# Recurrence maps in blocks of 64 keys by 64 queries on two column groups of TensorE

### Which function is being tuned?

```python
def step(S, xs):                       # forward; the backward one runs on flipped tensors
    qc, kc, vc, lfc = xs
    b = jnp.cumsum(lfc, axis=1)
    b_last = b[:, -1]
    o_inter = jnp.einsum('bthk,bhkv->bthv', qc * jnp.exp(b), S)
    decay = jnp.exp(jnp.where(tri, b[:, :, None] - b[:, None, :], -jnp.inf))
    scores = jnp.einsum('bthk,btshk,bshk->bhts', qc, decay, kc)
    o_intra = jnp.einsum('bhts,bshv->bthv', scores, vc)
    S_new = jnp.exp(b_last)[..., None] * S + jnp.einsum(
        'bshk,bshv->bhkv', kc * jnp.exp(b_last[:, None] - b), vc)
    return S_new, o_inter + o_intra
```

### Which lines change?

The diagonal and levels 0 to 5 lie wholly in the two 64x64 blocks on the diagonal of a 128x128 map. They are computed as two products per tile, 64 keys by 64 queries, where the second goes to PSUM partitions 64 to 127 (the second group of array columns) and to the same 64 PSUM columns as the first. `keep` reads and writes 64 columns per tile; the diagonal is a plain copy. After level 5 the own blocks of partitions 64 to 127 are moved to columns 64 to 127 of `maps`, once per group. Level 6 (keys of one half, queries of the other) is also two products of 64 by 64, and two plain copies. The mask holds six levels of 64 columns.

```diff
+BLOCK = 64
+INNER = BLOCK.bit_length() - 1
...
             def level(...)
+                h, n_q = 1 << lev, max(BLOCK, 1 << lev)
                 for j in range(J):
-                    cs = slice(j * P, (j + 1) * P)
-                    last = mm(turns.buf(name)[:, cs], k_level[:, cs], halves_of(b, QB, QF, lev, j * P, P))
+                    for r in range(P // BLOCK):
+                        at, side = j * P + r * BLOCK, r * BLOCK // h % 2
+                        if lev < INNER:
+                            queries = halves_of(b, QB, QF, lev, at, BLOCK)
+                        else:
+                            other = j * P + (r * BLOCK // h + 1 - 2 * side) * h
+                            queries = array(running[b], QB if side else QF)[:, other:other + h]
+                        last = mm(turns.buf(name)[r * BLOCK:(r + 1) * BLOCK, j * n_q:(j + 1) * n_q], k_level[:, at:at + BLOCK], queries)
                 turns.done(last)
...
             def diagonal(...)
                 for j in range(J):
-                    cs = slice(j * P, (j + 1) * P)
-                    last = mm(turns.buf("diag")[:, cs], k_both[:, cs], q_in(b)[:, cs])
+                    for r in range(P // BLOCK):
+                        cs = slice(j * P + r * BLOCK, j * P + (r + 1) * BLOCK)
+                        last = mm(turns.buf("diag")[r * BLOCK:(r + 1) * BLOCK, j * BLOCK:(j + 1) * BLOCK], k_both[:, cs], q_in(b)[:, cs])
                 turns.done(last)
...
             maps3 = q3(maps, J)
+            own_block = maps3[:, :, 0:BLOCK]
...
             def keep(lev, turns, name, turn):
                 turns.wait_filled(dve, name, turn)
                 dve.sem_inc(steps_apart, 1)
-                turns.release(V.copy_predicated(maps3, bc(mask3[:, lev, :], [J, P], 1), j3(turns.buf(name))), name)
+                h = max(1 << lev, BLOCK) if lev < NLEV else BLOCK
+                src = turns.buf(name)[:, 0:J * h].rearrange("p (j n) -> p j n", j=J)
+                if lev == NLEV:
+                    last = V.tensor_copy(own_block, src)
+                elif lev < INNER:
+                    last = V.copy_predicated(own_block, bc(mask3[:, lev, :], [J, BLOCK], 1), src)
+                else:
+                    for a in range(P // h):
+                        other = (a ^ 1) * h
+                        last = V.tensor_copy(maps3[a * h:(a + 1) * h, :, other:other + h], src[a * h:(a + 1) * h])
+                turns.release(last, name)
+
+            def own_blocks_in_place():
+                dve.drain()
+                for r in range(1, P // BLOCK):
+                    rs = slice(r * BLOCK, (r + 1) * BLOCK)
+                    V.tensor_copy(maps3[rs, :, rs], own_block[rs])
...
                     keep(lev, turns, f"lev{lev}", turn)
+                    if lev == INNER - 1:
+                        own_blocks_in_place()
                     join(b, lev)
```

More of the change, by code:

```diff
@@ L73, in constants @@
     put("ax_sin", fold(np.sin(ang)))
-    m = np.zeros((P, NLEV + 1, P), np.float32)
-    for lev in range(NLEV):
+    q = k // BLOCK * BLOCK + np.arange(BLOCK)[None, :]
+    m = np.zeros((P, INNER, BLOCK), np.float32)
+    for lev in range(INNER):
         h = 1 << lev
         m[:, lev] = (k // (2 * h) == q // (2 * h)) & (k // h != q // h)
-    m[:, NLEV] = k == q
     return c, m.reshape(P, -1), lam
@@ L626, in program @@
         states5 = states.rearrange("p (c d a v) -> p c d a v", c=3, d=2, a=GH)
-        hmask = w2.take(1024 // 4).bitcast(mybir.dt.uint8)
+        hmask = w2.take(INNER * BLOCK // 4).bitcast(mybir.dt.uint8)
         def q_in(b):
@@ L899, in second_pool @@
             pool.dma_start(p_kvrow, rows("mla_kva_norm_2", 0)).then_inc(loaded_on, 16)
-            pool.dma_start(oT[:, 2048:2048 + (NLEV + 1) * P], d["hmask"]).then_inc(loaded_mask, 16)
+            pool.dma_start(oT[:, 2048:2048 + INNER * BLOCK], d["hmask"]).then_inc(loaded_mask, 16)
             h_free.wait(pool, NG - 1)
@@ L1679, in second_dve @@
             dve.wait_ge(loaded_mask, 16)
-            V.tensor_copy(hmask, oT[:, 2048:2048 + (NLEV + 1) * P])
+            V.tensor_copy(hmask, oT[:, 2048:2048 + INNER * BLOCK])
             dve.drain()
-            mask3 = hmask.rearrange("p (l n) -> p l n", l=NLEV + 1)
+            mask3 = hmask.rearrange("p (l n) -> p l n", l=INNER)
             maps3 = q3(maps, J)
+            own_block = maps3[:, :, 0:BLOCK]
             j3 = lambda ap: q3(ap, J)
```

### What does the profiler show before the change?

How to read it: one execution, slowest core, us unless ns; L and a number is a source line. 1 busy time by engine, 2 the same in 40 slices (tenths; PEclk the granted TensorE clock), 3 DMA queues, 4 the chain that set the end, 5 groups by cost and what they waited for, 6 DMA issues and landing times.

```text
span 1839.3 us, 30011 instructions
## 1 busy us (share of the span) xinstructions
PE 1779.5 (97%) x11998; PEld 1607.2 (87%) x11998; DVE 1236.6 (67%) x1617; ACT 900.2 (49%) x1096; POOL 44.5 (2%) x47
## 2 busy tenths in 40 slices
PE   6999999998999999999999999999999999999998
PEld 5877799987977799989989999898999987899896
DVE  5888755546787765547386767767686786477874
ACT  5665533335564543335453545345354443365772
POOL 2000000000000000000000000000000000000130
PEclk9999999999999999999999999999999999999999
DMA  8567578554657567553322122212212223163113
GB/s 200 174 206 275 153 188 196 185 183 143 182 187 284 152 175 189 186 183 105 95 89 58 58 74 65 70 48 84 66 58 69 69 69 112 60 191 91 47 48 113
DMA packets 254806, 238.36 MB, mean 130 GB/s; under 512 B 32288, under 2 KB 217664, under 8 KB 254416
## 3 DMA queue, kind: packets, MB, share of 16 engines
q1 hardware_dynamic: 253440, 233.21, 41.6%
q0 software_dynamic: 1232, 3.25, 0.7%
HBM read 235.39 MB, written 1.05 MB: 129 GB/s over the span
## 4 chain that ended last, share of the span: by engine, by line
PE 83%; DVE 6%; ACT 3%; SPq 2%; DVEq 2%; DMA 2%; issue 1%; ACTq 1%
PE pg L1251 34%; PE pg L2518 33%; PE pm L1251 11%; PE pm L2518 2%; PE pm L1254 2%; SPq L2141 2%; DMA ring<-in_ada_w 1%; DVE ring_r L565 1%; PE pm L2521 1%; ACT ring_r L558 1%; DVEq L1730 1%; DVE ring_r L1694 0%; DMA ring<-in_w_in 0%; DVE ring L1728 0%; SPq L2119 0%
## 5 line engine op out<-in xcount | busy, mean ns | idle before, releaser
L565 DVE TENSOR_TENSOR ring_r<-ring,ring_r 128x2048 fp32r<-128x2048 f32 (+1 forms) x126 | 283.6, 2260 | 153.4 <-ACT ring_r L558 148.0
L1251 PE MATMUL pg<-ring_r,work_r 128*128 128x256 f32 (+3 forms) x1792 | 381.1, 324 | 2.0 <-DVE work_r L1700 1.0
L2518 PE MATMUL pg<-ring_r,work_r 128*128 128x512 f32 (+1 forms) x1776 | 375.6, 371 | 5.6 <-DVEq L2990 2.9
L2518 PEld LDWEIGHTS pg<-ring_r,work_r 128*128 128x128 f32 x1776 | 304.7, 188 | 68.2 <-issue 8.4
L1251 PE MATMUL pg<-ring_r 128*128 128x256 f32 (+3 forms) x1008 | 328.5, 326 | 3.6 <-DVEq L783 1.4
L2518 PE MATMUL pg<-work_r,ring_r 128*128 128x256 f32 x2688 | 318.8, 281 | 7.0 <-DVE ring_r L565 3.9
L2518 PEld LDWEIGHTS pg<-work_r,ring_r 128*128 128x128 f32 x2688 | 317.4, 188 | 8.5 <-DVE ring_r L565 4.8
L1251 PEld LDWEIGHTS pg<-ring_r,work_r 128*128 128x128 f32 x1792 | 301.1, 190 | 26.5 <-issue 2.8
L558 ACT ACTIVATE ring_r<-ring 128x2048 fp32r<-128x2048 f32 (+1 forms) x126 | 237.2, 1890 | 173.4 <-DMA ring<-in_w_ffn_up 71.1
L1251 PE MATMUL pg<-work_r,ring_r 128*128 128x512 f32 (+1 forms) x976 | 264.0, 360 | 0.0
L1251 PEld LDWEIGHTS pg<-ring_r 128*128 128x128 f32 x1008 | 192.0, 190 | 17.2 <-issue 2.3
(11 more groups left out here) (377 smaller groups left out, 2037.3 us busy)
## 6 DMA issues: line engine op xcount, KB each, us to landing
ring<-in_hg_w_in SPq DMA_DIRECT2D x80, 512.0 KB, 3.7
ring<-in_w_in SPq DMA_DIRECT2D x36, 1024.0 KB, 5.3
ring<-in_ada_w SPq DMA_DIRECT2D x24, 1024.0 KB, 7.0
ring<-in_w_ffn_gate SPq DMA_DIRECT2D x44, 512.0 KB, 4.0
ring<-in_w_ffn_up SPq DMA_DIRECT2D x44, 512.0 KB, 5.4
ring<-in_w_ffn_down SPq DMA_DIRECT2D x22, 1024.0 KB, 4.9
ring<-in_w_out SPq DMA_DIRECT2D x12, 1024.0 KB, 5.0
ring<-in_ple_w_gate SPq DMA_DIRECT2D x8, 1024.0 KB, 5.0
```

What stands on the lines that cost most here:

```text
L565: W.low_done(V.tensor_tensor(lo, W.raw(i, name)[:, 0:lo.shape[1]], W.hi(i, name).bitcast(f32), ALU.subtract))
L1251: return T.matmul(out_, lhsT, rhs, start=first, stop=last)
L2518: return T.matmul(out_, lhsT, rhs, start=first, stop=last)
```

### What were the times without the change?

| | |
|---|---|
| time, median of 3 (lowest, highest) | 1843.31 us (1840.21, 1844.03) |
| the profiled execution: its time, its span | 1841.41 us, 1839.3 us |
| TensorE busy over the span | 1779.5 us, 97% |
| VectorE busy | 1236.6 us, 67% |
| ScalarE busy | 900.2 us, 49% |
| granted TensorE clock, mean | 0.997 |
| chain that ended last: PE pg L1251, PE pm L1251 | 34%, 11% of the span |

### Did it help?

Faster: a run takes 1.7% less time than it did.

The changed kernel takes 1810.7 us (median of four runs, 1809.93 to 1812.07), the kernel before beside it 1842.3 us (1840.21 to 1844.03). The ratio is 0.983, with a 95% interval of 0.9813 to 0.9847: 31.6 us less. The profiled execution took 1809.93 us, with a span of 1807.8 us; the mean granted clock is 0.995 instead of 0.997.

A forecast was written before the change was run, and what follows sets the result against it. TensorE was taken to bound the recurrence. Saving 0.48 us on each of 64 maps gives 31 us, less 3 us for levels where VectorE comes last: 1815 us, range 1784 to 1852.

The forecast's parts named there:

- TensorE sets the pace, so what a map saves is on the path: In the recurrence TensorE is busy 645.04 of 650 us, so its time on a map is time on the path.
- A map at 1.15 us plus 0.15 us for changing the grouping: Each map on TensorE: 32 instructions in 1.15 us plus 0.15 us for regrouping the array there and back, 1.3 us.
- The 36 ns: Time per 64 by 64 instruction of a map on TensorE, taken as 36 ns for issue.
- the 28 ns of two perfectly overlapped ones: Best case for an instruction of a map if two column groups overlap: near 28 ns.
- Half-width weights cost about 55 ns, and only two groups at once make that a gain: TensorE's map products: 55 ns of pure load for 64 weight columns, with two column groups at once as the second gain.
- the 115 ns of the first block: Instructions with full-width weights and 64 queries took 115 ns each, as much as for 128, so 64 queries would gain nothing.
- The saving of 0.48 us a map: TensorE's map falls from 1.78 to 1.3 us; over 64 maps that saves 31 us.
- VectorE off the path, but 3 us lost to levels where it comes last: VectorE's 1332 ns copy halves, off the path; 3 us come off the gain for levels where VectorE now comes last.
- The 8.4 us that VectorE waited for maps: VectorE's wait for maps in one 75 us group, given as reason that it keeps up with the shorter levels.
- The strongest way to slower, that a small instruction costs at least 58 ns: Rival for TensorE's maps: 2.0 us a map with regrouping, 15 us lost, 1858 us; chance of slower by over 0.2% 0.22.
- the 58 ns of the 128x32 products by 256 in the first block: Existing matmuls on four column groups, 58 ns each: shown as overlap of groups, and in the rival as an instruction's least cost.

### Why was the prediction right, and where its steps missed?

The kernel went from 1842.3 to 1810.7 us; 1815 us were forecast, with 1784 to 1852 as the range. The main cause of the gain is that TensorE, which is busy for 645.04 of 650 us of the recurrence before the change, makes a map in 32 small products on two column groups that work at once, in 1.08 us instead of 1.78. With that change of TensorE alone, and VectorE's copies as before, the kernel took 1816.2 us, 25.6 us less than the kernel before it.

- **TensorE sets the pace, so what a map saves is on the path: right for seven of the eight groups.** A group inside the loop shortened from 80.47 to 76.00 us, which is what its maps saved (6.16 us) less what the eight projections behind them gave back (8 x 0.21 us). In the last group VectorE was on the path already before the change; it is judged below.
- **A map at 1.15 us plus 0.15 us for changing the grouping: the sum was right, its parts off.** Measured are 1.08 us (34 ns an instruction, 36 were taken) and 0.21 us, seen in the projection behind the map: 5.67 us for the 24 instructions that took 5.46. It is there with the two groups one after the other (5.67 us), with all 128 queries (5.66) and with four groups (5.66 to 5.73), so it comes with the changed grouping and not with the size of the products. The page "TensorEngine Tiling (Array Packing)" of the Trainium skill, under "Key Properties", says that a change of the tiling mode drains the engine; a loss of 0.2 us just behind the change agrees with it. The 36 ns had been put down to issue, and that reason was wrong though the size was near: with blocks of 32 keys by 32 queries an instruction took 10.8 ns. Why two groups at once give 34 and not the 28 ns of two perfectly overlapped ones stays open.
- **Half-width weights cost about 55 ns, and only two groups at once make that a gain: right.** With the same products in the order of one group after the other, an instruction took 57 ns, a map 1.83 us and the kernel 1860.4 us. That half-width weights are not enough showed when they were used on alternating groups with all 128 queries: 59 ns, 1.90 us and 1865.9 us. Each half of the idea alone made the kernel slower; both together give 34 ns. The same page of the Trainium skill says there that different tiles can load weights and multiply in parallel, and the trace agrees: 34 against 57 ns by order alone. What sets the 57 ns, the load of 64 columns (as the prediction had it) or the stream of 64 queries, was not told apart; and that 64 queries bring nothing with full-width weights rests on the 115 ns of the first block alone, as no run tried it in a map.
- **The saving of 0.48 us a map: too small for two of the eight.** Level 0, whose queries alternate between two arrays, fell from 2.67 to 1.49 us, and level 1 from 1.93 to 1.15 us. The mean net saving is 4.47 / 8 = 0.56 us. The price of all maps had been taken from levels 2 to 6.
- **VectorE off the path, but 3 us lost to levels where it comes last: none were lost, and in the last group it was not off the path.** In seven groups TensorE waits for no other engine before or after the change. In the last, which has no further projections beside it, the chain ran through VectorE before and does so now; with copies of 0.75 instead of 1.33 us the group went from 66.31 to 60.58 us, 1.3 us more than a group inside the loop gained. With the shorter copies alone, TensorE's products as before (a kernel that leaves the own blocks of keys 64 to 127 out of the maps), the time was 1842.1 against 1841.8 us. But they let the last 5.5 us through: with TensorE's change and the old copies the kernel took 1816.2 us, with the new ones 1810.7, two times whose ratios to the kernel before have intervals that just touch; 2.4 us of this lie in the last group, the rest at levels 2, 4 and 5 of the others. With each copy made twice, which is more work for VectorE than before the change, it took 1833.2 us. The 8.4 us that VectorE waited for maps, read from 75 of the 80.47 us of a group, say nothing of the single level.
- **The turn of the loop was not in the sum at all.** Four of the eight groups are two turns of a loop. Where it turns back, TensorE stands still for 4.54 us instead of 1.06, and its clock is at 0.50 for nearly 6 us of the work behind: 7.4 us now and 1.3 us before. All six kernels with 32 or 64 instructions a map, two of which changed nothing but TensorE's products, show 4.2 to 5.4 us there, both with 16 show 1.06 and 0.69 us. That these microseconds go to fetching instructions is only an inference, from the "issue" of the chain and from the instruction packets that the profile counts in the whole kernel (98 in the kernels with the short standstill, 106 with 4.2 to 4.6 us, 121 with 5.4 us); a transfer of weights runs in the same microseconds (over 300 GB/s; in the kernel before the change too), and may lengthen it. No run took the loop away or moved the transfer.
- **The strongest way to slower, that a small instruction costs at least 58 ns: refuted.** It costs 34 ns in the changed kernel and 10.8 ns with blocks of 32 on four groups. So the 58 ns of the 128x32 products by 256 in the first block were no floor; that their 256 moving columns made them is likely, but no run varied it.

So the forecast came within 4.3 us partly by luck, through errors that cancel. It gave 28 us of gain. The turn of the loop, left out, made that 6 us too much. On the other side 5 us were missing for levels 0 and 1, 3 us were taken off for VectorE where none were lost, and 1.3 us of the last group were not seen.

### What carries over to other kernels?

Where TensorE sets the pace and only blocks of a product are used, make just the blocks and let neighbouring instructions lie in different column groups: the order decides (34 against 57 ns). Small products one group after the other, or half-width weights with all the queries, gained nothing here. Set the price of regrouping (0.2 us a change here) against the saving, and price each stage from its own row, since one of them can be dearer by half. When the pacing engine gets shorter, the next one must have slack at every step, not on average, and the last turn of a pipeline, with nothing left beside it, can have another pace-setter; and in a loop look at the turn back, where the kernels with more instructions had the longer standstill and the low clock behind it.

### What did the runs show of the hardware that was not expected?

- An instruction with 128x32 fp32 weights and 32 queries (each product shows as two of them) costs 10.8 ns from start to start on four alternating column groups (64 in 0.69 us). One with 128x64 weights and 64 queries costs 34 ns on two alternating groups and 57 ns within one group.
- Moving data that alternate element by element between two arrays cost 167 ns an instruction at 128 columns, in pieces of two elements 121 ns, and 111 ns in pieces of four or more.
- After a standstill of 4.54 us TensorE's granted clock was 0.50 (1.2 GHz) for nearly 6 us of its work, and the loss behind the standstill (2.8 us) was more than half as large as the standstill itself. After one of 1.06 us it stayed at 1.00.
